# Memory attention of the sample rows: queries sent out in row groups, delta norm on GpSimd, two of eight row sums on ScalarE

## The chip, the cores and the metric

The kernel runs on one core of a Trainium2 chip. The metric is the device time of one launch in microseconds (us). Five engines run side by side, each with its own queue in program order, and meet by semaphores: TensorE (matmuls; PE in the profile, PEld for its weight loads), VectorE (DVE), ScalarE (ACT), GpSimd (POOL) and SyncE (SP), which issues nearly all DMAs.

## The reference

One inference step of a decoder layer for 256 prompt tokens and 8 sample rows, each row with its own caches. In float32 throughout:

```
h = rms_norm(x); one projection gives q/k/v of three branches and gate logits
branch A: sliding-window attention
branch B: gated delta rule; o_g = rms_norm(o_g, gdn_norm) * silu(z)   (per head of 128)
branch C: memory attention, 4 heads of 128:
    s = einsum('blhd,bmhd->bhlm', q, mem_k) * 128**-0.5     # m = 256 memory tokens
    p = softmax(s);  o = einsum('bhlm,bmhd->blhd', p, mem_v)
x += (sum_b sigmoid(gate_b) * (o_b @ w_branch[b])) @ w_out
x += MoE(rms_norm(x))            # 32 experts, top 4 of each row, weights from HBM
```

For the prompt the memory is one for all tokens. Each of the 8 sample rows has its own 256 memory keys and values (cache_mem_k, cache_mem_v), so its scores are 8 separate products of one query with 256 keys per head.

## The kernel before, in words

Activations lie transposed, features on the 128 partitions and 264 columns of tokens (256 prompt, 8 sample). The last work ahead of the experts runs in this order: the delta rule ends; the sample rows' states are updated; then comes the stretch that is changed; then branches 1 and 2, the output projection, the router, and the expert loop, two experts a turn.

Queues and order. Every engine's order is written out by hand. SP streams weights and caches through a ring of 12 places of 1 MB (8 for what comes ahead of the experts). A load into a place waits for the last reader of what lay there (`release`), and the loads wait in one queue: memory values (first for branch chunk 3, then chunk 7, then multiplies 2 and 4), branch weights, output weights, then expert weights, whose first loads go to spare room once `o_ready` and `gdn_stored` are signalled.

The changed stretch, sample memory attention. The memory keys lie with 128 tokens on the partitions and (half c, head h, feature d), 1024 numbers, along the columns. For each sample b of 8:

- TensorE sends the sample's query row (512 numbers) to all 128 partitions by a product whose weights, `pick8[0:8, b, :]`, are ones in row b and zero elsewhere. It goes to bank 1 or 2 (`ms_qb`). Then TensorE does chunk b of the first branch's projection (`branch(0, [b])`, 4 products of 128x128 by 264 columns, into banks 4 to 7, each reused once its merge is done).
- VectorE multiplies the keys with the query in the bank (`ms_mul`), sums each group of 128 columns into a column of `ms_T` (`ms_s`), and merges branch chunk b with its gate (`merge(0, [b])`).
- After sample 3 VectorE also scales the delta rule's output by its inverse root and gain (`norm_scale(3, ...)`, 4 instructions) and multiplies it with silu(z); this signals `o_ready`, for which the second branch waits.

The inverse roots come from ScalarE (`norm_root(3, ...)`, signal `hn_inv`), whose sums of squares are TensorE's `norm_sums(3, ...)` just ahead of the loop. Behind the loop TensorE does chunks 0 and 1 of the second branch, waits for all eight row sums, turns the scores (`ms_rows`), and softmax, value products and the rest of the branches follow. Every matmul of float32 stands as two records in the profile. ScalarE computes gate sigmoids beside the first samples; GpSimd only issues the stores of the states.

The loop on TensorE and the sum on VectorE:

```
for b in range(NB):
    if b >= 2:
        pe.wait_ge(*at("ms_mul", b - 1))
    mm(B[1 + b % 2][:, :], pick8[0:8, b, :], q_nat8[0:8, :]).then_inc(sem("ms_qb"), 1)
    branch(0, [b])
...
v.reduce_sum(ms_T4[:, :, b, :], mk_prod.rearrange("p (c h) d -> p c h d", c=2), AX).then_inc(sem("ms_s"), 1)
```

Of the kernel before, what the change touches and what calls it, by code (L numbers as in the profile page):

```python
# [22 lines left out]
ALU = mybir.AluOpType  # L23
ACT = mybir.ActivationFunctionType
AX = mybir.AxisListType.X

P = 128
# [3 lines left out]
NB = 8  # L31
T = NP_TOK + NB
# [4 lines left out]
HD_M, H_M, MEM = 128, 4, 256  # L37
# [48 lines left out]
def inverse_out(s, c):  # L86
# [3 lines left out]
    if INVERSE[s][3][0] == "copy":  # L90
# [30 lines left out]
    "dve_delta": [("gd_cum_evac", 1), ("gd_small", 1), ("gd_min", 1), ("gd_dec", 2), ("gd_at", 2), ("gd_qk_done", 2),  # L121
                  ("inv", 2 * len(INVERSE) - INV_COPIES), ("gd_s1_evac", 1), ("gd_r", 1), ("gdn_state_ready", 1), ("gs_kq", 1),
                  ("gs_v", 1)],
    "dve_memory": [("ms_q", 1), ("o_ready", 1), ("ms_m", 1), ("ms_p", 1), ("ms_pT", 1), ("ms_done", 1)],
    "dve_router": [("x1", 8), ("sqT", 1), ("rs_ready", 1), ("top", 1), ("sel", 1), ("gate_ready", 1), ("pick_0", 2), ("sel_rows", 1),
                   ("more", 1), ("hot", 1), ("items_ready", 1)],
}
# [13 lines left out]
def build_program(nc, ctx, A, O):  # L141
# [8 lines left out]
    def sem(name):  # L150

        if name not in where:
            return handle(name)
        chain, i = where[name]
        signalled[name] = signalled.get(name, 0) + 1
        for before_it, count in CHAINS[chain][:i]:
            assert signalled.get(before_it, 0) == count, (name, before_it)
        assert signalled[name] <= CHAINS[chain][i][1], name
        return handle(chain)

    def at(name, n):

        if name not in where:
            return handle(name), n + (name in PRIMED)
        chain, i = where[name]
        return handle(chain), sum(count for _, count in CHAINS[chain][:i]) + n
# [20 lines left out]
    def cols(region, a, n):  # L187
        return region[:, a:a + n]

    def grid(v, n):  # L190
        return v.rearrange("p (k n) -> p k n", n=n)


    ident, ones, tri_strict = take(P), take(P), take(P)
# [26 lines left out]
    cv_flat, zT_flat, qm_flat = take(12 * T), take(4 * T), take(4 * T)  # L221
    cv, zT, qm = grid(cv_flat, T), grid(zT_flat, T), grid(qm_flat, T)
    int_tmp, prm = cols(zT_flat, 0, 3 * P).bitcast(I32), cols(zT_flat, 3 * P, P)
    region_cv = arena[:, at_cv:at_cv + 20 * T]
    G_flat = take(KD * T)
# [196 lines left out]
    gs_sq = cols(region_q, 320, 64).rearrange("p (n c) -> p n c", c=2)  # L422
    gs_by_row = cols(Kn_flat, 0, 1024)

    pick8 = grid(Kn_flat, P)
    q_nat8 = cols(Vm_flat, 0, 512)
    ms_T = cols(Vm_flat, 512, 64)
    ms = cols(Vm_flat, 576, NP_TOK)
    ms_pT = cols(Vm_flat, 832, 64)
    mk_prod = grid(cols(G_flat, 0, 1024), P)  # L430
    ms_pv = grid(cols(G_flat, 1024, 1024), 512)

    mT = grid(cols(cv_flat, 0, KD * T), T)
# [50 lines left out]
    def bc(v, n):  # L484

        return v.unsqueeze(len(v.shape)).broadcast_to([*v.shape, n])

    def mid(v, n):

        return v.unsqueeze(1).broadcast_to([v.shape[0], n, v.shape[1]])  # L490
# [89 lines left out]
    def _(pool):  # L580
# [55 lines left out]
        def store(dst, src):  # L636
            pool.dma_start(dst, src).then_inc(sem("stored"), 16)
            n_store[0] += 1
# [25 lines left out]
        pool.wait_ge(*at("gs_state_ready", 8))  # L664
        for j in range(2):
            store(O["gdn_s"][0].rearrange("b h k v -> k (b h) v")[:, 16 * j:16 * j + 16, :], s_out3[:, 16 * j:16 * j + 16, :])
        pool.wait_ge(*at("stored", 16 * n_store[0]))
        pool.nop().then_inc(sem("gdn_stored"), 1)

# [11 lines left out]
    def _(pe):  # L681
        def mm(out, lhsT, rhs, start=True, stop=True):
            return nc.tensor.matmul(out, lhsT, rhs, start=start, stop=stop, skip_group_check=True)  # L683

        def tr(out, in_):
            n = in_.shape[0]
            return nc.tensor.transpose(out, in_, ident[0:n, 0:n])  # L687
# [74 lines left out]
        def branch(j, chunks=range(8)):  # L762

            for d in chunks:
                i = PC_BR[BRANCHES[j]] + d // 4
                has_landed(pe, i)
                w = grid(slot(i), 512)
                m = 8 * j + d
                if m >= 4:
                    pe.wait_ge(*at("merged", m - 3))  # L770
                for c in range(4):
                    ins = mm(B[4 + m % 4][:, 0:T], w[:, c, P * (d % 4):P * (d % 4) + P], oT[:, 4 * BRANCHES[j] + c, :],
                             start=(c == 0), stop=(c == 3))
                ins.then_inc(sem("branch"), 1)
# [319 lines left out]

        pe.wait_ge(*at("gs_state_ready", 8))
        for h in range(H_M):
            ins = tr(B[0][0:NB, P * h:P * h + P], qm[:, h, 2 * P:T])
        ins.then_inc(sem("ms_q_ps"), 1)

        norm_sums(3, ones, sq3)  # L1100
        pe.wait_ge(*at("hn_rt", 21))
        pe.wait_ge(*at("ms_q", 1))
        for b in range(NB):
            if b >= 2:
                pe.wait_ge(*at("ms_mul", b - 1))
            mm(B[1 + b % 2][:, :], pick8[0:8, b, :], q_nat8[0:8, :]).then_inc(sem("ms_qb"), 1)
            branch(0, [b])

        pe.wait_ge(*at("o_ready", 1))
        branch(1, [0, 1])  # L1110
        pe.wait_ge(*at("late_out", 28))
        pe.wait_ge(*at("ms_s", 8))
        for c in range(2):
            ins = tr(B[0][0:32, P * c:P * c + P], ms_T[:, 32 * c:32 * c + 32])
        ins.then_inc(sem("ms_rows"), 1)
# [287 lines left out]
    def _(act):  # L1403
# [221 lines left out]
        gate_sigmoids(1)  # L1625
        gate_sigmoids(2)

        act.wait_ge(*at("ms_m", 1))
        fn(ms[0:32, :], ms[0:32, :], ACT.Exp, bias=stat[0:32, 1:2], scale=HD_M ** -0.5,
           accum_out=stat[0:32, 2:3]).then_inc(sem("ms_e"), 1)  # L1630
# [124 lines left out]
    def _(dve):  # L1755
        v = nc.vector

        def step(ins):
            link(dve, "dve_step", ins)

        def norm_scale(s, dst, gains):

            dve.wait_ge(*at("hn_inv", s + 1))
            for i in range(HN[s]):
                v.scalar_tensor_tensor(dst(i), dst(i), gains(i), rt[:, i, :], ALU.mult, ALU.mult).then_inc(sem("hn_done"), 1)  # L1765

        def column(i):
            return colp[:, i:i + 1]
# [99 lines left out]
        norm_scale(1, lambda i: qsk[:, i, :], lambda i: column(C_QS if i < 4 else C_KS))  # L1868
        norm_scale(2, lambda i: cv[:, i, :], lambda i: HD_G ** -0.5 if i < 4 else 1.0)
        dve.wait_ge(*at("z_sg", 1))  # L1870
        step(v.tensor_tensor(zT_flat, zT_flat, G_flat[:, 0:4 * T], ALU.mult))
        dve.wait_ge(*at("dc_act", 1))
        step(v.scalar_tensor_tensor(gt0, gt0, 0.0, gt1, ALU.max, ALU.add))
        step(v.tensor_tensor(gt0, gt0, mid(alog_b, 3), ALU.mult))
# [220 lines left out]


        dve.wait_ge(*at("gd_s2", 1))
        v.tensor_copy(pick8[0:8, :, :], bc(ident[0:8, 0:8], P))
        dve.wait_ge(*at("ms_q_ps", 1))
        v.tensor_copy(q_nat8[0:8, :], B[0][0:8, :]).then_inc(sem("ms_q"), 1)  # L2100
        ms_T4 = ms_T.rearrange("p (c b h) -> p c b h", c=2, h=4)
        for b in range(NB):
            i = PC_MK + b // 2
            has_landed(dve, i)
            dve.wait_ge(*at("ms_qb", b + 1))
            kb = grid(slot(i)[:, 1024 * (b % 2):1024 * (b % 2) + 1024], 512)
            v.tensor_tensor(mk_prod.rearrange("p (c h) d -> p c (h d)", c=2), kb, mid(B[1 + b % 2][:, :], 2),
                            ALU.mult).then_inc(sem("ms_mul"), 1)
            dve.wait_ge(*at("ms_mul", b + 1))
            v.reduce_sum(ms_T4[:, :, b, :], mk_prod.rearrange("p (c h) d -> p c h d", c=2), AX).then_inc(sem("ms_s"), 1)  # L2110
            if b == 0:
                dve.wait_ge(*at("gates", 1))
            merge(0, [b])
            dve.wait_ge(*at("ms_s", b + 1))
            if b == 3:
                norm_scale(3, lambda i: oT[:, 4 + i, :], lambda i: column(C_GDN))
                dve.wait_ge(*at("hn_done", 21))
                v.tensor_tensor(oT_flat[:, 4 * T:8 * T], oT_flat[:, 4 * T:8 * T], zT_flat, ALU.mult).then_inc(sem("o_ready"), 1)
        dve.wait_ge(*at("ms_rows", 1))
        step(v.tensor_copy(ms[0:32, :], B[0][0:32, 0:256]))  # L2120
        step(v.tensor_reduce(stat[0:32, 0:1], ms[0:32, :], AX, ALU.max))
# [217 lines left out]
```

## Time and profile before

| what | value |
|---|---|
| time of three runs, median (lowest to highest) | 1396.43 us (1395.31 to 1396.91) |
| span of the profiled execution, first to last instruction | 1393.1 us |
| busy PE / PEld | 1341.2 us (96%) / 695.7 us (50%) |
| busy DVE / ACT / POOL | 434.8 us (31%) / 270.6 us (19%) / 23.5 us (2%) |
| chain that ended last, by engine | PE 74%, DMA 18%, DVE 3%, ACT 3% |
| DMA, mean over the span | 333 GB/s, 464.47 MB |

The profile is one execution, and it states a span and no time of its own; the median of the three runs lies 3.3 us above it. A busy share is an average over very different stages: from about 500 us on the DMA engines move some 425 GB/s without a break, before that they often stand idle. So the views below are those of the changed stretch and of what hangs on it. In a timeline each row gives start, duration, engine, line, operation and tiles; the bracket at the end is idle time before it and who ended it. Consecutive instructions of one kind stand as one row with their number. All matmuls carry the line of one helper (L683, turns L687), so they are told apart by shape.

### The profile page before, as it was taken

Reading aid. Unit: us, or ns where it says so; the run is one execution under the profiler, and the core shown is the slowest. Engines: PE = TensorE matmul, PEld = TensorE weight load, DVE = VectorE, ACT = ScalarE, POOL = GpSimd, SP = SyncE. Lnnn points to the kernel's source line nnn. Section 1 sums busy time; section 2 is a strip of 40 time slices with the busy share of each in tenths; the row PEclk is TensorE's granted clock in tenths of the full one; section 3 lists DMA queues with packets and bytes.
Section 4 is the critical chain, followed back from the end, with each engine's and each line's share of the span. In section 5 each row is a group of like instructions: output and inputs, shape, how many; then the busy total and the mean of one; then the engine's idle time right before and its main releaser. Section 6 shows DMA issues by size and latency. Waiting matters only on the chain.

```text
span 1393.1 us, 17602 instructions
## 1 busy us (share of the span) xinstructions
PE 1341.2 (96%) x6380; PEld 695.7 (50%) x6380; DVE 434.8 (31%) x1163; ACT 270.6 (19%) x563; POOL 23.5 (2%) x53
## 2 busy tenths in 40 slices
PE   9999999999999999999999999999999999999998
PEld 7887777896676333333433333333333333334333
DVE  3135343635832213312232122322213322133222
ACT  3313642213214111110111101111110111101111
POOL 3000000000000000000000000000000000000000
PEclk9999999999999999999999999999999999999999
DMA  9754232114597889999999999999999999999995
GB/s 301 226 181 131 85 94 89 35 61 157 203 353 302 335 331 427 424 426 426 428 427 425 428 424 426 428 426 425 425 425 427 429 424 427 425 426 429 425 426 224
DMA packets 84696, 464.47 MB, mean 333 GB/s; under 512 B 5523, under 2 KB 41469, under 8 KB 51712
## 3 DMA queue, kind: packets, MB, share of 16 engines
q1 hardware_dynamic: 82960, 458.28, 81.2%
q0 software_dynamic: 1520, 5.40, 1.2%
q8 instruction: 29, 0.48, 0.1%
q10 hardware_dynamic: 176, 0.22, 0.1%
q14 instruction: 11, 0.09, 0.0%
HBM read 459.09 MB, written 5.83 MB: 334 GB/s over the span
## 4 chain that ended last, share of the span: by engine, by line
PE 74%; DMA 18%; DVE 3%; ACT 3%; issue 1%; ACTq 0%; SPq 0%; DVEq 0%
PE bank L683 69%; DMA ring<-in_w_mlp 18%; PE bank L687 5%; ACT arena L1659 0%; ACT arena L1415 0%; ACT arena L1554 0%; DVE arena L2229 0%; ACT arena L1553 0%; DVE arena L1906 0%; ACT L1415 0%; DVE arena L1920 0%; DVE arena L1910 0%; DVE arena L2238 0%; DVE arena L2235 0%; DVE arena L1971 0%
## 5 line engine op out<-in xcount | busy, mean ns | idle before, releaser
L683 PE MATMUL bank<-ring,arena 128*64 128x512 f32 (+3 forms) x3264 | 708.9, 581 | 31.9 <-DMA ring<-in_w_mlp 21.9
L683 PEld LDWEIGHTS bank<-ring,arena 128*64 128x64 f32 (+2 forms) x3264 | 236.2, 138 | 457.3 <-issue 382.8
L683 PE MATMUL bank<-arena 128*128 128x128 f32 (+14 forms) x1260 | 299.3, 393 | 10.7 <-POOLq L588 1.7
L683 PE MATMUL bank<-arena,ring 128*128 128x264 f32 (+1 forms) x1136 | 266.7, 388 | 2.4 <-DVE arena L2094 1.0
L683 PEld LDWEIGHTS bank<-arena 128*128 128x128 f32 (+6 forms) x1260 | 170.5, 180 | 133.1 <-issue 91.3
L683 PEld LDWEIGHTS bank<-arena,ring 128*128 128x128 f32 x1136 | 210.4, 190 | 47.4 <-issue 9.9
L2217 DVE COPY arena<-bank 128x512 f32<-128x512 f32 x32 | 22.2, 692 | 530.9 <-PE bank L683 530.9
L687 PEld LDWEIGHTS bank<-arena 128*128 128x128 f32 (+6 forms) x712 | 83.8, 164 | 55.0 <-issue 47.2
L687 PE MATMUL bank<-arena 128*128 128x128 f32 (+6 forms) x712 | 104.3, 280 | 3.5 <-DVE arena L1920 1.3
L1696 ACT ACTIVATE arena<-bank 128x512 f32<-128x512 f32 x32 | 19.1, 598 | 392.3 <-PE bank L683 392.3
L1692 ACT ACTIVATE arena<-bank 64x512 f32<-64x512 f32 x63 | 37.3, 593 | 148.5 <-PE bank L683 147.8
L2229 DVE TENSOR_TENSOR arena<-bank,arena 128x512 f32<-128x512 f32 x64 | 44.1, 688 | 52.0 <-PE bank L687 52.0
L2222 DVE TENSOR_TENSOR arena<-arena,bank 128x264 f32<-128x264 f32 x120 | 50.2, 428 | 25.7 <-PE bank L683 25.1
L1687 ACT ACTIVATE arena<-arena 128x256 f32<-128x256 f32 x64 | 26.6, 416 | 122.1 <-DVE arena L2231 122.1
L1711 ACT ACTIVATE arena<-bank 128x512 f32<-128x512 f32 x30 | 18.0, 599 | 73.1 <-PE bank L683 73.1
L2238 DVE TENSOR_TENSOR arena<-arena 128x256 f32<-128x256 f32 x64 | 27.3, 427 | 7.5 <-ACT arena L1687 5.8
L2262 DVE TENSOR_SCALAR arena<-arena 128x64 f32 (+3 forms) x96 | 22.7, 302 | 20.8 <-issue 20.8
L2235 DVE SCALAR_TENSOR_TENSOR arena<-arena 128x256 f32<-128x256 f32 x64 | 27.3, 426 | 2.5
L2268 DVE TENSOR_SCALAR arena<-arena 128x64 f32 (+3 forms) x90 | 17.0, 247 | 35.0 <-issue 35.0
L1722 ACT ACTIVATE arena<-bank 128x512 f32<-128x512 f32 x30 | 16.3, 595 | 52.7 <-PE bank L687 52.7
L1765 DVE SCALAR_TENSOR_TENSOR arena<-arena 128x264 f32<-128x264 f32 x21 | 8.4, 466 | 47.3 <-ACT arena L1417 47.3
L2231 DVE TENSOR_SCALAR arena<-arena 128x256 f32<-128x256 f32 x64 | 18.9, 295 | 2.2
(329 smaller groups left out, 409.3 us busy)
## 6 DMA issues: line engine op xcount, KB each, us to landing
ring<-in_w_mlp SPq DMA_DIRECT2D x126, 2048.0 KB, 22.9
ring<-in_w_mlp SPq DMA_DIRECT2D x128, 1024.0 KB, 19.6
ring<-in_w_in SPq DMA_DIRECT2D x25, 1024.0 KB, 5.3
ring<-in_w_branch SPq DMA_DIRECT2D x6, 1024.0 KB, 10.1
ring<-in_w_mem_kv SPq DMA_DIRECT2D x4, 1024.0 KB, 21.2
ring<-in_cache_mem_k SPq DMA_DIRECT2D x4, 1024.0 KB, 5.3
ring<-in_cache_mem_v SPq DMA_DIRECT2D x4, 1024.0 KB, 6.6
ring<-in_w_out SPq DMA_DIRECT2D x4, 1024.0 KB, 9.0
```

What stands on the lines that cost most here:

```text
L683: return nc.tensor.matmul(out, lhsT, rhs, start=start, stop=stop, skip_group_check=True)
L687: return nc.tensor.transpose(out, in_, ident[0:n, 0:n])
L1687: fn(sg[half], hid[half][:, 0:256], ACT.Sigmoid, scale=ALPHA).then_inc(sem("sg"), 1)
L1692: fn(y_e[64 * u:64 * u + 64, 512 * r:512 * r + 512], B[4][64 * r:64 * r + 64, :], ACT.Copy).then_inc(sem("y_evac"), 1)
L1696: fn(h_sb[:, 0:512], B[0][:, :], ACT.Copy).then_inc(sem("h_act"), 1)
L2217: v.tensor_copy(h_sb[:, 512:1024], B[1][:, :]).then_inc(sem("h_dve"), 1)
L2222: v.tensor_tensor(xT[:, d, :], xT[:, d, :], B[5 + d % 3][:, 0:T], ALU.add).then_inc(sem("acc_done"), 1)
L2229: v.tensor_tensor(grid(t, BLK), grid(B[2 + half][:, :], BLK), bc(own, BLK), ALU.add).then_inc(sem("e_step"), 1)
L2231: v.tensor_scalar(t[:, 0:256], t[:, 0:256], LIMIT, None, ALU.min).then_inc(sem("glu"), 1)
L2235: v.scalar_tensor_tensor(t[:, 256:512], t[:, 256:512], 1.0, t[:, 0:256], ALU.add, ALU.mult).then_inc(sem("e_step"), 1)
L2238: v.tensor_tensor(act_e[:, 256 * half:256 * half + 256], t[:, 256:512], sg[half], ALU.mult).then_inc(sem("act"), 1)
L2262: ins = v.tensor_scalar(gpick[0:n, c, BLK * u:BLK * u + BLK], block_of(first)[0:n, :], expert_col(pos_n, n, c, e), expert_col(gate_n, n, c ...
```

## The change

What it does, part by part:

- Queries. In place of a turn of the 8 sample columns of each head into 8 rows, a product with 32 columns (the last 24 prompt tokens and the 8 samples) puts the rows on each of the four groups of 32 partitions. The pick weights hold, in group g, sample g (t = 0) and sample g + 4 (t = 1).
- Sending out. Two sets of four products, one from each row group of 32 partitions, write banks 0 to 3; the second set waits for the fourth multiply. The set stands ahead of chunks 0 to 4, the second ahead of chunks 5 to 7. The wait for `late_out` 28 moves ahead of the first set.
- Row sums. For samples 3 and 6 ScalarE does the sum: eight copies in place with accumulator, each over 128 columns. The products now have two buffers; a multiply waits for the sum of two samples earlier.
- Delta norm. The gain is multiplied into the gate once, early (`scalar_tensor_tensor` at line 1871). GpSimd, behind its stores, multiplies the delta output with the inverse roots and then with the gate, and signals `o_ready`.

```
+    mk_prod = [grid(cols(G_flat, 1024 * i, 1024), P) for i in range(2)]
+    ACT_SUMS = (3, 6)
...
+        pool.wait_ge(*at("z_ready", 1))
+        pool.wait_ge(*at("hn_inv", 4))
+        step(pool.tensor_tensor(oT_flat[:, 4 * T:8 * T], oT_flat[:, 4 * T:8 * T], rt.rearrange("p k n -> p (k n)")[:, 0:4 * T],
+                                ALU.mult))
+        pool.tensor_tensor(oT_flat[:, 4 * T:8 * T], oT_flat[:, 4 * T:8 * T], zT_flat, ALU.mult).then_inc(sem("o_ready"), 1)
         pool.wait_ge(*at("stored", 16 * n_store[0]))
...
         for h in range(H_M):
-            ins = tr(B[0][0:NB, P * h:P * h + P], qm[:, h, 2 * P:T])
+            for g in range(4):
+                ins = mm(B[0][32 * g:32 * g + 32, P * h:P * h + P], qm[:, h, T - 32:T], ident)
...
-        for b in range(NB):
-            if b >= 2:
-                pe.wait_ge(*at("ms_mul", b - 1))
-            mm(B[1 + b % 2][:, :], pick8[0:8, b, :], q_nat8[0:8, :]).then_inc(sem("ms_qb"), 1)
-            branch(0, [b])
+        pe.wait_ge(*at("late_out", 28))
+        def queries_to_all(t):
+            if t:
+                pe.wait_ge(*at("ms_mul", 4))
+            for g in range(4):
+                mm(B[g][:, :], q_pick[32 * g:32 * g + 32, t, :], q_rows[32 * g:32 * g + 32, :]).then_inc(sem("ms_qb"), 1)
+        queries_to_all(0)
+        branch(0, range(0, 5))
+        queries_to_all(1)
+        branch(0, range(5, 8))
...
-        pe.wait_ge(*at("ms_s", 8))
+        pe.wait_ge(*at("ms_s", 6))
+        pe.wait_ge(*at("ms_s_act", 2))
...
+        for b in ACT_SUMS:
+            act.wait_ge(*at("ms_mul", b + 1))
+            for c in range(2):
+                for h in range(H_M):
+                    prod = mk_prod[b % 2][:, 4 * c + h, :]
+                    a = 32 * c + 4 * b + h
+                    ins = fn(prod, prod, ACT.Copy, accum_out=ms_T[:, a:a + 1])
+            ins.then_inc(sem("ms_s_act"), 1)
...
-        v.tensor_copy(pick8[0:8, :, :], bc(ident[0:8, 0:8], P))
+        for g in range(4):
+            a = 32 * g
+            v.tensor_copy(q_pick[a:a + 32, :, :], bc(ident[a:a + 32, a + 24 + g:a + 29 + g:4], P))
...
+            if b - 2 in ACT_SUMS:
+                dve.wait_ge(*at("ms_s_act", ACT_SUMS.index(b - 2) + 1))
+            elif b >= 2:
+                dve.wait_ge(*at("ms_s", sum(i not in ACT_SUMS for i in range(b - 1))))
...
-            if b == 3:
-                norm_scale(3, lambda i: oT[:, 4 + i, :], lambda i: column(C_GDN))
-                dve.wait_ge(*at("hn_done", 21))
-                v.tensor_tensor(oT_flat[:, 4 * T:8 * T], oT_flat[:, 4 * T:8 * T], zT_flat, ALU.mult).then_inc(sem("o_ready"), 1)
```

## Rows read from the trace of the kernel before

**Rows 1.** Chain of waits in time order: start, us, engine, tile, line, instructions.
```profile
346.80 27.93 PE bank L683 x96
...
387.36 17.89 PE bank L683 x80
...
692.46 24.17 DMA ring<-in_w_mlp
```
**Rows 2.** Waits of SP's queue, whole span: us in total, times, longest.
```profile
SPq L517 <- PE bank L683: 777.0, 246, 20.2
```
**Rows 3.** Windows: length, busy PE, PEld, DVE, ACT, POOL; PEclk, DMA share, GB/s.
```profile
348.03:373.44 25.41, 25.41 (x89) 15.62 (x90) 24.42 (x29) 7.49 (x6) 0.00 (x0) 1.00 0.39 136
445.00:455.00 10.00, 8.73 (x46) 4.10 (x47) 4.58 (x18) 6.46 (x10) 0.00 (x0) 1.00 0.05 14
```
**Rows 4.** Timeline of TensorE, 346 to 375 us: start, duration, then as explained above.
```profile
346.80 1.12 PE L683 MATMUL bank<-arena 8*128 8x512 f32 x2 [1.17 <-ACT arena L1415]
347.85 2.05 PE L683 MATMUL bank<-arena,ring 128*128 128x264 f32 x8
...
369.10 5.63 PE L683 MATMUL bank<-arena,ring 128*128 128x264 f32 x24
374.57 0.38 PE L687 MATMUL bank<-arena 128*32 128x128 f32 x2
```
**Rows 5.** Timeline of VectorE, 342 to 374 us.
```profile
342.34 0.68 DVE L2098 COPY arena<-arena 8x1024 f32<-8x1024 f32 x1
343.88 0.68 DVE L2100 COPY arena<-bank 8x512 f32<-8x512 f32 x1 [0.87 <-PE bank L687]
348.03 1.22 DVE L2107 TENSOR_TENSOR arena<-ring,bank 128x1024 f32<-128x1024 f32 x1 [3.47 <-PE bank L683]
...
359.89 1.70 DVE L1765 SCALAR_TENSOR_TENSOR arena<-arena 128x264 f32<-128x264 f32 x4
...
362.80 1.22 DVE L2107 TENSOR_TENSOR arena<-ring,bank 128x1024 f32<-128x1024 f32 x1
...
365.53 1.21 DVE L2107 TENSOR_TENSOR arena<-ring,bank 128x1024 f32<-128x1024 f32 x1
366.77 1.22 DVE L2110 TENSOR_REDUCE arena<-arena 128x8 f32<-128x1024 f32 x1
...
368.25 1.21 DVE L2107 TENSOR_TENSOR arena<-ring,bank 128x1024 f32<-128x1024 f32 x1
...
372.22 1.22 DVE L2110 TENSOR_REDUCE arena<-arena 128x8 f32<-128x1024 f32 x1
```
**Rows 6.** Timeline of TensorE: products in column groups, then in row groups.
```profile
321.20 1.96 PE L683 MATMUL bank<-ring,arena 128*32 128x128 f32 x64 [0.62 <-DVE arena L2050]
...
336.39 2.00 PE L683 MATMUL bank<-arena 32*128 32x512 f32 x14
338.32 2.05 PE L683 MATMUL bank<-arena,ring 128*128 128x264 f32 x8
```
**Rows 7.** Timeline of ScalarE: exponentials with accumulator, then the changed stretch.
```profile
201.79 0.39 ACT L1553 ACTIVATE arena<-arena 128x128 f32<-128x128 f32 x1
202.08 0.19 ACT L1553 ACTIVATION_READ_ACCUMULATOR arena<-arena 128x1 f32 x1
202.17 0.49 ACT L1554 ACTIVATE arena<-arena 128x256 f32<-128x256 f32 x1
...
348.06 1.09 ACT L1417 ACTIVATE arena<-arena 128x1056 f32<-128x1056 f32 x1
...
354.29 1.28 ACT L1629 ACT_TABLE_LOAD   x1
```
**Rows 8.** Instruction groups of GpSimd by form: busy us, mean ns, idle before.
```profile
L674 POOL TENSOR_SCALAR arena<-arena 128x128 f32<-128x128 f32 x3 | 1.6, 545 | 0.0
...
L609 POOL CAST arena<-arena 128x384 f32<-128x384 int32 x1 | 0.5, 508 | 0.1
```
**Rows 9.** Timeline of SP's queue: issues of the memory values.
```profile
359.04 13.61 SPq L502 DMA_DIRECT2D ring<-in_cache_mem_v  x4
```

More of the change, by code:

```diff
@@ L123 @@
                   ("gs_v", 1)],
-    "dve_memory": [("ms_q", 1), ("o_ready", 1), ("ms_m", 1), ("ms_p", 1), ("ms_pT", 1), ("ms_done", 1)],
+    "dve_memory": [("ms_q", 1), ("ms_m", 1), ("ms_p", 1), ("ms_pT", 1), ("ms_done", 1)],
     "dve_router": [("x1", 8), ("sqT", 1), ("rs_ready", 1), ("top", 1), ("sel", 1), ("gate_ready", 1), ("pick_0", 2), ("sel_rows", 1),
@@ L423, in build_program @@
     gs_by_row = cols(Kn_flat, 0, 1024)
-    pick8 = grid(Kn_flat, P)
-    q_nat8 = cols(Vm_flat, 0, 512)
+    q_pick = grid(cols(Kn_flat, 0, 2 * P), P)
+    q_rows = cols(Vm_flat, 0, 512)
     ms_T = cols(Vm_flat, 512, 64)
@@ L429, in build_program @@
     ms_pT = cols(Vm_flat, 832, 64)
-    mk_prod = grid(cols(G_flat, 0, 1024), P)
+    mk_prod = [grid(cols(G_flat, 1024 * i, 1024), P) for i in range(2)]
+    ACT_SUMS = (3, 6)
     ms_pv = grid(cols(G_flat, 1024, 1024), 512)
@@ L1102, in _ @@
         pe.wait_ge(*at("ms_q", 1))
-        for b in range(NB):
-            if b >= 2:
-                pe.wait_ge(*at("ms_mul", b - 1))
-            mm(B[1 + b % 2][:, :], pick8[0:8, b, :], q_nat8[0:8, :]).then_inc(sem("ms_qb"), 1)
-            branch(0, [b])
+        pe.wait_ge(*at("late_out", 28))
[8 more added lines that the diff above has]
+        branch(0, range(5, 8))
         pe.wait_ge(*at("o_ready", 1))
         branch(1, [0, 1])
-        pe.wait_ge(*at("late_out", 28))
-        pe.wait_ge(*at("ms_s", 8))
+        pe.wait_ge(*at("ms_s", 6))
+        pe.wait_ge(*at("ms_s_act", 2))
         for c in range(2):
@@ L1870, in _ @@
         dve.wait_ge(*at("z_sg", 1))
-        step(v.tensor_tensor(zT_flat, zT_flat, G_flat[:, 0:4 * T], ALU.mult))
+        v.scalar_tensor_tensor(zT_flat, zT_flat, column(C_GDN), G_flat[:, 0:4 * T], ALU.mult, ALU.mult).then_inc(sem("z_ready"), 1)
         dve.wait_ge(*at("dc_act", 1))
@@ L2097, in _ @@
         dve.wait_ge(*at("gd_s2", 1))
-        v.tensor_copy(pick8[0:8, :, :], bc(ident[0:8, 0:8], P))
+        for g in range(4):
+            a = 32 * g
+            v.tensor_copy(q_pick[a:a + 32, :, :], bc(ident[a:a + 32, a + 24 + g:a + 29 + g:4], P))
         dve.wait_ge(*at("ms_q_ps", 1))
-        v.tensor_copy(q_nat8[0:8, :], B[0][0:8, :]).then_inc(sem("ms_q"), 1)
+        v.tensor_copy(q_rows, B[0][:, :]).then_inc(sem("ms_q"), 1)
         ms_T4 = ms_T.rearrange("p (c b h) -> p c b h", c=2, h=4)
@@ L2106, in _ @@
             kb = grid(slot(i)[:, 1024 * (b % 2):1024 * (b % 2) + 1024], 512)
-            v.tensor_tensor(mk_prod.rearrange("p (c h) d -> p c (h d)", c=2), kb, mid(B[1 + b % 2][:, :], 2),
+            prod = mk_prod[b % 2]
+            if b - 2 in ACT_SUMS:
+                dve.wait_ge(*at("ms_s_act", ACT_SUMS.index(b - 2) + 1))
+            elif b >= 2:
+                dve.wait_ge(*at("ms_s", sum(i not in ACT_SUMS for i in range(b - 1))))
+            v.tensor_tensor(prod.rearrange("p (c h) d -> p c (h d)", c=2), kb, mid(B[b % 4][:, :], 2),
                             ALU.mult).then_inc(sem("ms_mul"), 1)
-            dve.wait_ge(*at("ms_mul", b + 1))
-            v.reduce_sum(ms_T4[:, :, b, :], mk_prod.rearrange("p (c h) d -> p c h d", c=2), AX).then_inc(sem("ms_s"), 1)
+            if b not in ACT_SUMS:
+                dve.wait_ge(*at("ms_mul", b + 1))
+                v.reduce_sum(ms_T4[:, :, b, :], prod.rearrange("p (c h) d -> p c h d", c=2), AX).then_inc(sem("ms_s"), 1)
             if b == 0:
@@ L2113, in _ @@
             merge(0, [b])
-            dve.wait_ge(*at("ms_s", b + 1))
-            if b == 3:
-                norm_scale(3, lambda i: oT[:, 4 + i, :], lambda i: column(C_GDN))
-                dve.wait_ge(*at("hn_done", 21))
-                v.tensor_tensor(oT_flat[:, 4 * T:8 * T], oT_flat[:, 4 * T:8 * T], zT_flat, ALU.mult).then_inc(sem("o_ready"), 1)
         dve.wait_ge(*at("ms_rows", 1))
```

## The prediction

> **What bounds the kernel now.** I read the chain of waits first, in order of time. Through the changed stretch it is TensorE in one piece, 346.80 to 374.73 us, and TensorE again up to the last merge near 405; DMA enters it only at 692 [rows 1]. The reader is to see that no other engine owns a piece there. Behind it come the expert weights. SP's own waits say what holds them back: 246 of its loads waited for TensorE to free a ring place, 777.0 us in all [rows 2]. The stretches agree: from 445 to 455 the DMA engines are 5% busy, everything that has a place having landed, so the weight stream restarts when TensorE's first expert layer frees a place [rows 3]. Later the stream runs without a break and is the bound, but its start hangs on TensorE. So a microsecond taken from TensorE's path before 405 should come off the end one for one.
>
> Next the stretch itself. Between 348.03 and 373.44 VectorE is busy 24.42 of 25.41 us and TensorE all of it [rows 3]: two engines, both nearly full, taking turns sample by sample. TensorE's last piece before the scores are turned begins at 369.10, and the turn starts at 374.57 [rows 4]; VectorE's last row sum ends at 372.22 + 1.22 = 373.44 [rows 5]. So TensorE decides by 1.1 us, VectorE is next. The sum must therefore follow both.
>
> **The change, part by part.**
>
> *Queries.* Four turns become 16 products of 32 columns in four column groups. The same form stands in the trace: 64 matmul records, 32 products, took 1.96 us [rows 6], so 16 take 0.98. Their successor, the norm sums, may slip by that much at most; TensorE then waits 1.17 us for ScalarE's logarithms anyway [rows 4], so I cost it at nothing (without that cover: 0.98). On VectorE one pick copy of 0.68, begun at 342.34, becomes four over a quarter of the columns: between 4 x 0.17 and 4 x 0.68 us, so done between 343.0 and 345.1; the query copy behind them takes 0.68 as before [rows 5] and ends by 345.8, before 346.80. Nothing; I take the lower end, the copies being smaller than the row's.
>
> *Sending the queries out.* Eight single products go, two sets of four come. A single one costs 346.80 to 347.85, 1.05 us, to the next matmul [rows 4]. Four in four row groups: 14 records, seven products, took 336.39 to 338.32 = 1.93 us [rows 6], two rounds of 0.97. I take 1.05 for a set; if the groups did not overlap it would be 4 x 1.05 = 4.2. The set's products write banks 0 to 3, and the second set must wait for the fourth multiply. Behind that wait on TensorE stand chunks 5 to 7 of the first branch and all that follows.
>
> *VectorE.* The delta norm and its gate leave it (359.89 to 362.80, 2.91 us), and two of eight row sums (1.22 each). A sample costs 365.53 to 368.25 = 2.72 us back to back; a multiply starts 348.03 - 346.80 = 1.23 us after its product and takes 1.22; a sample without row sum costs 2.72 - 1.24 = 1.48 [rows 4, 5].
>
> *ScalarE.* Each of the two samples brings eight in-place copies of 128x128 with accumulator. The nearest row, an exponential of that shape, starts 0.38 us before the next instruction behind its accumulator read (201.79 to 202.17), so 8 x 0.387 = 3.1 us; without overlap it would be 0.39 + 0.19 = 0.58, so 4.6 us [rows 7]. I take 3.1, as that row has shape and accumulator alike. ScalarE has nothing else: its last load of a table starts at 354.29 [rows 7]. That load, 1.28 us, now falls behind the sums, 368.5 to 369.8; its user comes only after a copy, a maximum and a scaling of the turned scores on VectorE, so nothing (without that cover, up to 1.28).
>
> *GpSimd.* Its two products of 1056 columns start when the inverse roots are there, 348.06 + 1.09 = 349.2 [rows 7]. No row has a two-input product. From below, the cast of 384 columns gives 1.32 ns a column, 1.4 us; from above, 545 ns for 128 gives 4.5 us [rows 8]. By the upper end GpSimd is done at 358.2. What waits for it, chunk 0 of the second branch, comes at 364.0 (below). Hidden with 5.8 us to spare; the mark that the states are stored, queued behind them on GpSimd, is first wanted by SP's expert loads, behind all value and output loads. The Trainium skill (GPSIMD Engine Reference, section Performance versus the Vector engine) calls two-input products there about half as fast as VectorE's and gives 4497 ns for 2048 columns: an estimate of 2.3 us each here, done at 353.8, and the sum stays.
>
> *The gain in the gate.* One VectorE operation near 158 changes kind at the same size; nothing.
>
> **The sum.**
> - First set at 346.80, first multiply 348.03 as before.
> - Multiplies 1 to 3 follow at 2.72: the fourth ends 348.03 + 3 x 2.72 + 1.22 = 357.41.
> - TensorE meanwhile: set 1.05, five chunks at (374.57 - 369.10)/3 = 1.82, idle from 356.95. The second set starts at 357.45.
> - Fifth multiply at 357.45 + 1.23 = 358.68, sixth at 361.40. The sixth needs ScalarE's first sums: 357.45 + 3.1 = 360.6, in time.
> - Seventh at 364.12, done 365.34; ScalarE's second sums end at 365.4 + 3.1 = 368.5. VectorE's last row sum ends 364.12 + 1.48 + 2.48 = 368.1.
> - TensorE: second set to 358.50, chunks 5 to 7 to 363.96, two chunks of the second branch to 367.6. It waits 1.0 us, and the turn starts at 368.6.
>
> Before it was 374.57: 6.0 us less. Of 27.8 us between first product and turn, TensorE keeps 2 x 1.05 + 10 x 1.82 = 20.3 of work and gains pauses of 0.5 and 1.0; what is late next is VectorE with ScalarE's second sums behind it.
>
> What follows keeps its order. The value loads wait in SP's queue for chunks 3 and 7 of the first branch; before, the last of the four was issued at 372.65, 1.9 us before the turn [rows 9]; now the release comes at 363.96, 4.6 us before it. Branch, output and expert loads hang on TensorE and move with it. Span 1393.1 - 6.0 = 1387.1 us. The median of the runs, 1396.43, lies 3.3 us above that span; I take this as lying outside it: 1396.43 - 6.0 = 1390.4.
>
> **Rivals.**
>
> *ScalarE's sums do not overlap their reads.* At 4.6 us the first sums end at 362.05 and hold the sixth multiply by 0.65; the second end 4.7 after 365.99, at 370.7, and the turn follows at 370.8. Gain 3.8: 1392.6. For: the wait ends last in my sum. Against: eight such pairs in a row ran overlapped [rows 7].
>
> *The row groups do not overlap.* Sets of 4.2 us: the first half ends 360.1, the second set 364.3, three chunks 369.8, two more 373.4. Gain 1.2: 1395.2. Against: seven products in 1.93 us [rows 6].
>
> *The stream absorbs it.* If the weight stream were itself full from the first load on, the end would not move: 1396.4. For: DMA is in the chain from 692 [rows 1]. Against: its idle stretch at 445 to 455 [rows 3].
>
> *GpSimd stops VectorE (slower).* Both read SBUF, and no row shows them at work together. If VectorE stood still while GpSimd's two products run, from 349.2, the fourth multiply and all behind it would slip by their whole time. It decides at 6.0 us in all, 3.0 each; at the upper price, 9.0, the turn comes at 377.6: 1399.4. At 1.4 each the gain is 3.2. For: the second product's price is open. The Trainium skill (SBUF — State Buffer, section SBUF: two separate sides) says the port shared by the two is an exclusive lock, taken by VectorE only with two SBUF inputs or in a two-port mode. By that rule nothing would stop: the multiply and the merge read one bank and one SBUF tile, the row sum one tile; no run here shows it yet.
>
> **How the numbers follow.** Forecast as summed 0.74, sums without overlap 0.12, row groups 0.04, absorbed 0.05, VectorE stopped 0.05. The forecast's own range is 1389.2 to 1391.8: 0.6 for the set and sum prices, 0.8 for the spread of the three runs (1395.31 to 1396.91). With the second case: 1388.8 to 1393.6. A run of this kernel tells 0.2%, 2.8 us, from nothing. Faster: 0.74 + 0.12 = 0.86. Same: row groups and absorbed, 0.09. Slower: 0.05.
>
> **What would show it.** Right: a set of four row-group products in about 1 us; multiplies 2.72 apart; eight ScalarE copies in 3.1 us; the GpSimd products done before 364; the turn 21.8 us after the first set, before 27.8; the first expert layer (454.24 before) 6 us earlier with DMA still idle ahead of it. Wrong: multiplies above 1.3 us while GpSimd runs; TensorE waiting for GpSimd at the second branch; an expert stream that starts no earlier; a turn later than 372.

## The result, and the profile after

The median of nine runs of the changed kernel is 1390.4 us (1388.5 to 1391.5), the time that was forecast. The nine runs of the kernel before, made beside them, have the median 1396.43 us as well, but they go up to 1405.14. By these two medians the gain is the 6.0 us of the forecast. The ratio of the two kernels, which takes in all these runs, the three of before at 1399.32, 1400.99 and 1405.14 too, is 0.9942 (95% interval 0.9927 to 0.9958). On 1396.43 us that is 1388.3 us: 8.1 us less (5.9 to 10.2), 2.1 us more gain than forecast and 0.5 us under the low end of the range, 1388.8. So the direction and the mechanism came out, and the range did not hold the number. The profiled execution has a span of 1389.0 us and took 1390.8 us, so 1.8 us lies outside a span, not 3.3.

First the chain of waits of the changed kernel in time order (start, us, engine, tile, line), against [rows 1]:

```profile
360.45 1.23 DVE arena L2138
...
368.62 1.23 DVE arena L2142
...
369.89 0.40 PE bank L693 x2
...
449.39 17.59 PE bank L689 x84
...
687.61 24.53 DMA ring<-in_w_mlp
```

Before, TensorE owned the stretch in one piece. Now VectorE's merges, multiplies and row sums own its second half up to the turn at 369.89. The first expert layer, 449.39, starts 4.85 us earlier than 454.24, its row in the chain of before:

```profile
454.24 17.59 PE bank L683 x84
```

The chain's first DMA wait, 687.61, also comes 4.85 us earlier than [rows 1]. The changed stretch and the empty DMA queues ahead of the experts, as in [rows 3] (length; busy PE, PEld, DVE, ACT, POOL; PEclk, DMA share, GB/s):

```profile
349.79:369.84 20.05, 19.32 (x88) 15.14 (x88) 18.91 (x22) 11.33 (x38) 4.88 (x2) 1.00 0.57 202
440.00:450.00 10.00, 8.76 (x46) 4.08 (x47) 4.77 (x18) 6.45 (x10) 0.00 (x0) 1.00 0.05 13
```

The first row runs from the first multiply to the end of the last row sum: 20.05 us where it was 25.41, with VectorE at 18.91 and TensorE at 19.32, so both are still nearly full. The second shows DMA at 5% again, so the stream still restarts from TensorE. TensorE in this stretch, answering [rows 4, 6]:

```profile
337.98 2.00 PE L689 MATMUL bank<-arena 32*128 32x512 f32 x14
...
348.56 1.14 PE L689 MATMUL bank<-arena 32*128 32x512 f32 x8 [0.57 <-ACT arena L1430]
349.63 9.20 PE L689 MATMUL bank<-arena,ring 128*128 128x264 f32 x40
359.23 1.14 PE L689 MATMUL bank<-arena 32*128 32x512 f32 x8 [0.40 <-DVE arena L2138]
360.30 9.20 PE L689 MATMUL bank<-arena,ring 128*128 128x264 f32 x40
369.89 0.40 PE L693 MATMUL bank<-arena 128*32 128x128 f32 x2 [0.38 <-DVE arena L2142]
```

A set of four products takes 348.56 to 349.63, 1.07 us, where eight single ones took 1.05 each. TensorE pauses 0.40 us before the second set and 0.38 before the turn. From first set to turn are 21.33 us, before 27.77. VectorE, answering [rows 5]:

```profile
343.93 1.73 DVE L2124 COPY arena<-arena 32x256 f32<-32x256 f32 x4
...
349.79 1.22 DVE L2138 TENSOR_TENSOR arena<-ring,bank 128x1024 f32<-128x1024 f32 x1 [3.03 <-PE bank L689]
...
352.52 1.21 DVE L2138 TENSOR_TENSOR arena<-ring,bank 128x1024 f32<-128x1024 f32 x1
...
357.97 1.21 DVE L2138 TENSOR_TENSOR arena<-ring,bank 128x1024 f32<-128x1024 f32 x1
359.09 0.43 DVE L2115 TENSOR_TENSOR arena<-bank,ring 128x264 f32<-128x264 f32 x1
360.45 1.22 DVE L2138 TENSOR_TENSOR arena<-ring,bank 128x1024 f32<-128x1024 f32 x1 [0.93 <-issue]
...
368.62 1.22 DVE L2142 TENSOR_REDUCE arena<-arena 128x8 f32<-128x1024 f32 x1
```

The multiplies are 2.73 us apart (349.79 to 352.52), the fourth sample has no sum, and VectorE stands idle for 0.93 us. The profile puts that down to "issue"; the multiply behind it starts 1.22 us after the second set, as the first one starts 1.23 us after the first, so it is a wait for that set. ScalarE's sums, answering [rows 7], and GpSimd's two products, answering [rows 8]:

```profile
359.21 0.31 ACT L1649 ACTIVATE arena<-arena 128x128 f32<-128x128 f32 x1 [3.18 <-DVE arena L2138]
...
359.52 0.29 ACT L1649 ACTIVATE arena<-arena 128x128 f32<-128x128 f32 x1
...
369.41 0.19 ACT L1649 ACTIVATION_READ_ACCUMULATOR arena<-arena 128x1 f32 x1
369.61 1.28 ACT L1653 ACT_TABLE_LOAD   x1
371.39 0.51 ACT L1653 ACTIVATE arena<-arena 32x256 f32<-32x256 f32 x1 [0.49 <-DVE arena L2149]
```
```profile
351.06 2.43 POOL L670 TENSOR_TENSOR arena<-arena 128x1056 f32<-128x1056 f32 x1 [4.35 <-ACT arena L1432]
353.57 2.44 POOL L672 TENSOR_TENSOR arena<-arena 128x1056 f32<-128x1056 f32 x1
```

The copies start some 0.3 us apart (359.21, 359.52); eight with their reads run from 359.21 to about 361.66. ScalarE's last read ends at 369.60, VectorE's last sum at 369.84, and the turn follows VectorE. The table load still ends before VectorE hands the scaled scores over: the exponential waits 0.49 us for VectorE. GpSimd is done at 356.01.

### The profile page after: what moved, and what is told of

It reads as the page before. It is cut to its first block, busy times and chain, and to the rows that moved or that the text cites. A ratio compares the mean times of both kernels' runs of the same rounds, so it can differ in the third digit from the quotient of the medians.

```text
span 1389.0 us, 17686 instructions
## 1 busy us (share of the span) xinstructions
PE 1335.7 (96%) x6408; PEld 695.2 (50%) x6408; DVE 430.2 (31%) x1159; ACT 275.4 (20%) x595; POOL 28.4 (2%) x55
## 4 chain that ended last, share of the span: by engine, by line
PE 51%; DMA 20%; DVE 2%; issue 0%; ACT 0%; SPq 0%; DVEq 0%
PE bank L689 48%; DMA ring<-in_w_mlp 20%; PE bank L693 3%; DVE arena L2138 0%; DVE arena L2256 0%; DVE arena L2262 0%; DVE arena L2265 0%; ACT arena L1683 0%; DVE arena L2258 0%; DVE arena L2142 0%; ACT L1677 0%; DVE arena L2115 0%; DVE arena L2213 0%; DVE arena L2259 0%; DVE arena L2203 0%
## 5 line engine op out<-in xcount | busy, mean ns | idle before, releaser
L689 PE MATMUL bank<-arena 128*128 128x128 f32 (+14 forms) x1292 | 293.5, 390 | 10.5 <-POOLq L589 1.7
L689 PEld LDWEIGHTS bank<-arena 128*128 128x128 f32 (+7 forms) x1292 | 169.4, 178 | 131.5 <-issue 89.4
L693 PEld LDWEIGHTS bank<-arena 128*128 128x128 f32 (+5 forms) x708 | 83.3, 164 | 55.9 <-issue 47.2
L693 PE MATMUL bank<-arena 128*128 128x128 f32 (+5 forms) x708 | 103.6, 280 | 4.4 <-DVE arena L1944 1.3
```

## The experiments

Each is the changed kernel but for the edit shown (the first: the kernel before), timed in alternation with the kernel before unless a single run is named. "Set to turn" is the time from TensorE's first query product to the turn of the scores.

**The delta norm alone.** In the kernel before only the norm goes to GpSimd and the gain into the gate.

```
# kernel before
+        pool.tensor_tensor(... inverse roots ...); pool.tensor_tensor(... zT_flat ...).then_inc(sem("o_ready"), 1)
-            if b == 3:
-                norm_scale(3, ...); v.tensor_tensor(... zT_flat ...).then_inc(sem("o_ready"), 1)
```

> The kernel before with one part of the change: the delta norm and its gate on GpSimd. Queries go out sample by sample, all eight row sums are VectorE's. Two engines in turns (my theory): TensorE decided before, with 27.77 us from the first query product to the turn of the scores, none of it idle; taking 2.9 us from VectorE changes nothing there: 27.8 us, time within 0.5 us of before. VectorE alone decides (rival): the 2.9 us come off, 24.9 us, time 2.9 us less. GpSimd stops VectorE (rival): multiplies beside GpSimd's two products are longer than 1.22 us.

Measured: ratio 1.0008 (0.9989 to 1.0026), 1396.19 us; set to turn 375.94 - 348.18 = 27.76. Taking 2.91 us from VectorE gives nothing while TensorE decides. TensorE's timeline of this kernel shows why: behind each single product come its chunk and the next product, without a pause, for all eight samples.

```profile
348.18 1.12 PE L688 MATMUL bank<-arena 8*128 8x512 f32 x2 [1.16 <-ACT arena L1420]
349.23 2.05 PE L688 MATMUL bank<-arena,ring 128*128 128x264 f32 x8
...
370.48 5.63 PE L688 MATMUL bank<-arena,ring 128*128 128x264 f32 x24
375.94 0.38 PE L692 MATMUL bank<-arena 128*32 128x128 f32 x2
```

**The row groups alone.** Delta norm back on VectorE, all eight row sums there too.

```
-    ACT_SUMS = (3, 6)
+    ACT_SUMS = ()
...
+            if b == 3:
+                norm_scale(3, ...); v.tensor_tensor(... zT_flat ...).then_inc(sem("o_ready"), 1)
```

> The changed kernel with its query part alone: two sets of four products from row groups, while the delta norm is VectorE's again, after sample 3, and VectorE does all eight row sums. Two engines in turns: VectorE now decides; 1.23 to the first multiply, four samples of 2.72, the norm 2.91, three samples of 2.72, and 2.48 to the end of the last sum: 25.7 us to the turn, 2.1 less than before. TensorE's products alone decide (rival): 27.77 less six products of 1.05: 21.5 us, 6.3 less. Start of the program (rival to the step of the sum that failed): the first set starts up to 2 us earlier or later than in another execution, whatever the kernel, so single spans differ by that much and medians don't.

Measured: set to turn 380.22 - 354.49 = 25.73, so 2.0 us less than before; ratio 0.9994 (0.9977 to 1.0012), 1395.69 us. TensorE now waits for VectorE, and behind its longest pause its clock falls. Its timeline, and a window behind the turn (columns as above):

```profile
380.22 0.61 PE L688 MATMUL bank<-arena 128*32 128x128 f32 x2 [2.99 <-DVE arena L2136]
380.62 4.96 PE L684 MATMUL bank<-arena,ring 128*128 128x264 f32 x16
```
```profile
380.00:382.00 2.00, 1.78 (x6) 1.41 (x7) 1.57 (x6) 0.07 (x1) 0.00 (x0) 0.50 1.03 398
```

After a pause of 2.99 us the granted clock is 0.50, the lower of the two levels (1.2 GHz), and the next 16 chunk records take 4.96 us; at full clock 16 such records take 3.74 (377.61 below). So 1.2 of the 2.0 us go back at once. The rest of this execution gives back more: from the states' products, 343.90, to its end, 1402.4, are 1058.5 us, against 1393.1 - 336.39 = 1056.7 before, with the clock down again between 432 and 440 us. The ratio, whose interval holds both 0 and 2 us, can't show that; the rows can.

**Row groups and GpSimd, no sum on ScalarE.**

```
-    ACT_SUMS = (3, 6)
+    ACT_SUMS = ()
```

> The changed kernel with the row sums of samples 3 and 6 back on VectorE (queries in row groups, delta norm on GpSimd). Two engines in turns: the fifth multiply follows the fourth sample at 1.23 + 4 x 2.72 = 12.1 us, the last sum ends 3 x 2.72 + 2.48 later: turn at 22.8 us after the first set, 5.0 less than before; ScalarE's part is worth the other 1.4. TensorE decides already (rival): 21.3 us as in the changed kernel, ScalarE's sums worth nothing.

Measured: set to turn 377.38 - 354.56 = 22.82; ratio 0.9965 (0.9948 to 0.9982), 1392.32 us. From the states' products (343.98, the mark just ahead of the stretch) to the end of its execution, 1396.5, are 1052.5 us, 4.2 less than before. TensorE pauses 1.87 us before the turn, and its next 16 chunk records take 3.74 us: no fall of the clock.

```profile
343.98 2.00 PE L689 MATMUL bank<-arena 32*128 32x512 f32 x14
...
377.38 0.39 PE L693 MATMUL bank<-arena 128*32 128x128 f32 x2 [1.87 <-DVE arena L2141]
377.61 3.74 PE L689 MATMUL bank<-arena,ring 128*128 128x264 f32 x16
```

**The changed kernel again**, unaltered, beside these three.

> The changed kernel unaltered, timed again beside the others. The stretch from the first set to the turn was 21.33 us in its profile, against 27.77: 6.4 less. If that is all of the gain, the ratio comes to 1 - 6.4/1396.4 = 0.9954. If the changed kernel gains more than the stretch shows (the first measurement's 0.9942 is 8.1 us), the ratio stays near 0.994 and something outside the stretch gives 1.7 us.

Measured: 0.9953 (0.9939 to 0.9967), 1389.88 us; set to turn 374.69 - 353.35 = 21.34. The steps of the four kernels are thus 0.0, 2.0, 4.95 and 6.4 us: GpSimd alone gives nothing, and behind the row groups the same edit gives 25.73 - 22.82 = 2.91, the whole of what it took off VectorE. The ratio agrees with the stretch's 6.4 us (0.9954), so this comparison shows no gain outside it.

**GpSimd made late.** Five more products of the same size, on data that nobody reads afterwards, between the two; a single run. It asks what the chunk that waits for GpSimd costs, and whether VectorE slows down beside GpSimd.

```
+        for _ in range(5):
+            step(pool.tensor_tensor(spare_rt, spare_rt, zT_flat, ALU.mult))
         pool.tensor_tensor(... zT_flat ...).then_inc(sem("o_ready"), 1)
```

> The changed kernel with five more products of 1056 columns on GpSimd between its two, on data that nothing reads afterwards. This finds the point from which GpSimd decides. It took 2.43 us a product and was done 7.4 us after the first set; five more put its signal at 20.0 us after the first set, while TensorE reaches the second branch at 17.3. Theory (hidden until TensorE gets there): the second branch starts 20.1 us after the set, the turn 3.6 later: 23.7 us instead of 21.3. GpSimd stops VectorE (rival): the multiplies beside the products grow past 1.22 us and the fifth multiply comes later than 12 us after the first set. GpSimd slowed by VectorE (rival): its products grow past 2.5 us and the turn comes later than 24 us.

Measured: 1400.09 us, one run. GpSimd, VectorE beside it, TensorE, and the windows around the wait:

```profile
354.87 2.43 POOL L670 TENSOR_TENSOR arena<-arena 128x1056 f32<-128x1056 f32 x1 [4.35 <-ACT arena L1435]
357.38 12.49 POOL L674 TENSOR_TENSOR arena<-arena 128x1056 f32<-128x1056 f32 x5
369.95 2.42 POOL L675 TENSOR_TENSOR arena<-arena 128x1056 f32<-128x1056 f32 x1
```
```profile
368.23 1.22 DVE L2145 TENSOR_REDUCE arena<-arena 128x8 f32<-128x1024 f32 x1
...
371.18 1.21 DVE L2141 TENSOR_TENSOR arena<-ring,bank 128x1024 f32<-128x1024 f32 x1
```
```profile
372.43 5.52 PE L692 MATMUL bank<-arena,ring 128*128 128x264 f32 x16 [2.69 <-POOL arena L675]
377.79 0.38 PE L696 MATMUL bank<-arena 128*32 128x128 f32 x2
```
```profile
372.00:374.00 2.00, 1.57 (x4) 1.27 (x5) 1.95 (x3) 1.98 (x11) 0.37 (x1) 0.64 1.00 360
374.00:376.00 2.00, 2.00 (x7) 1.49 (x6) 0.00 (x0) 0.70 (x1) 0.00 (x0) 0.50 1.00 372
```

GpSimd's end, 372.37, comes 20.0 us after the first set, and TensorE's second branch starts with it, as expected. Multiply and row sum stay at 1.21 to 1.22 us beside seven GpSimd products. The turn, however, comes 25.42 us after the set, not 23.7: TensorE had paused 2.69 us, its clock falls to the lower level, and the two chunks take 5.52 us. So in this execution the wait for GpSimd cost 1.8 us beyond its length.

**The wait for the inverse roots moved behind the first set.** The set writes banks 0 to 3; the wait guards banks 4 to 7, which the sums of squares used and the chunks write next. It was run once, then timed.

```
-        pe.wait_ge(*at("hn_rt", 21))
...
         queries_to_all(0)
+        pe.wait_ge(*at("hn_rt", 21))
```

> The changed kernel with one wait of TensorE moved: the first set of query products goes ahead of the wait for ScalarE's last logarithm, which only the branch chunks behind it need. In the changed kernel TensorE waited 0.57 us there. Theory (two engines in turns, both starting from the first set): set, multiplies and turn all start 0.5 us earlier after the norm sums; 21.3 us from set to turn stay. Rival: the copy of the query rows ends last there, so less than 0.2 us comes of it.

> The changed kernel with the first set ahead of the wait for ScalarE's last logarithm, now timed. In the trace the way from the state products to the turn was 31.27 us, against 31.91 in the changed kernel and 38.18 before. If the stretch is all, the ratio to before is 1 - 6.9/1396.5 = 0.9951, some 0.5 us under the changed kernel beside it, less than these runs can tell apart.

Measured: the single run 1387.63 us; timed 0.9939 (0.9916 to 0.9961), 1388.47 us. TensorE's timeline of the single run:

```profile
336.60 2.00 PE L689 MATMUL bank<-arena 32*128 32x512 f32 x14
...
343.55 4.14 PE L689 MATMUL bank<-arena 128*32 128x128 f32 x48
...
367.87 0.39 PE L693 MATMUL bank<-arena 128*32 128x128 f32 x2 [0.39 <-DVE arena L2142]
```

The pause of 0.57 us before the set is gone (40 and 8 records stand as one row of 48), and from the states' products at 336.60 to the turn are 31.27 us, against 369.89 - 337.98 = 31.91 in the changed kernel: 0.64 us, in both executions alike (336.38 to 367.65 in the timed one). So the rival, that the copy of the query rows ends last, falls. This version has the lowest median, but the runs can't tell 0.6 us from none.

**Work for TensorE at the start.** In the changed kernel's profiled execution the states' products start at 337.98, before at 336.39: 1.59 us later, though the change touches nothing ahead of them but one gate operation. The delay arises in the first 20 us. Windows at that place, of the kernel before and of the changed one:

```profile
16.00:18.00 2.00, 2.00 (x10) 1.69 (x9) 0.00 (x0) 0.00 (x0) 0.00 (x0) 0.91 0.97 248
```
```profile
16.00:18.00 2.00, 2.00 (x6) 1.59 (x5) 0.00 (x0) 0.00 (x0) 0.00 (x0) 0.50 1.11 339
```

TensorE is busy in both, at the lower level in the second. Products whose result nobody reads were put between the turns of the prompt rows, in the changed kernel and in the one with the moved wait:

```
+        def fill(n):
+            for _ in range(n):
+                mm(B[5][:, 0:P], ones, ones)
...
             if k >= 4:
+                fill(1)
                 pe.wait_ge(*evacuated(k - 3))
...
         ins.then_inc(sem("rs_b"), 1)
+        fill(4)
```

> The changed kernel with unused 128x128 products at the start of the program: one ahead of each of the last four turns of x, four behind the products that spread the row scales. Theory: the executions differ at the start because TensorE's granted clock falls to half beside the pauses there (12 to 19 us in the changed kernel's profile, 12 to 17 in that of before); filled pauses keep it at full level, the products of 264 columns run at 0.22 us from the first on, and the median drops by 1.5 to 3 us against the changed kernel (ratio to before about 0.994). Rival: the clock falls for another reason; then the fillers only add up to 1.5 us.

> The changed kernel with both: the wait behind the first set and the fillers at the start. Theory: gains of 0.5 and 1.5 to 3 us add up, ratio to before about 0.9935. Rival: as for the fillers, about 0.9955.

Measured: 0.9942 (0.9922 to 0.9962), 1389.99 us, and 0.9944 (0.9924 to 0.9965), 1389.13 us, so nothing beside the kernels without fillers. In the first profile the products of 264 columns at the start ran at full pace (16 records in 3.74 us); in the second, with the same fillers, they took 5.11 us. There the first 12 records of turns, ahead of the first filler, already took 3.35 us, against 2.17 in the first profile, so the pace was low before a filler could hold it up; and the delta norm alone, without fillers, has 3.81 us for those 16 records. So the fillers do not ensure the full pace and gain nothing, and the theory that pauses between the turns let the clock fall at the start is not borne out; what sets it there stays open. In the first profile the clock was at the lower level later, between 192 and 202 and between 240 and 250 us, where there are no fillers.

**The changed kernel a third time**, beside the moved wait.

> The changed kernel unaltered, beside the kernel with the moved wait. If its gain is the stretch's 6.4 us, the ratio to before is 0.9954 and the three ratios scatter about it; if something else is gained, they stay near 0.994.

Measured: 0.9945 (0.9926 to 0.9964), 1389.07 us. The three ratios, 0.9942, 0.9953 and 0.9945, are thus one near 0.9954 and two near 0.994, and don't settle whether something else is gained. By chance this profiled execution meets the stretch at the time of the one before: its states' products start at 336.37, those of [rows 6] at 336.39. So its rows can be read against the forecast without a shift. TensorE, then the chain:

```profile
336.37 2.00 PE L689 MATMUL bank<-arena 32*128 32x512 f32 x14
...
346.96 1.14 PE L689 MATMUL bank<-arena 32*128 32x512 f32 x8 [0.57 <-ACT arena L1430]
...
368.29 0.39 PE L693 MATMUL bank<-arena 128*32 128x128 f32 x2 [0.39 <-DVE arena L2142]
```
```profile
447.79 17.59 PE bank L689 x84
...
686.00 25.10 DMA ring<-in_w_mlp
```

The turn is at 368.29 (before 374.57, so 6.28 us less), the first expert layer at 447.79 (before 454.24, 6.45 less), and the span is 1387.3 us against 1393.1, 5.8 less.

## Where the prediction was right, and which step failed

The step that failed is the term of the range for the spread of the runs, below; the turn, the span and what follows came out as summed.

**Right: the turn, and that the rest follows.** The forecast put the turn at 368.6 and the span at 1387.1; the execution that starts alike has 368.29 and 1387.3. As forecast, TensorE has two pauses and the turn waits for another engine; of the two that were near, VectorE decides and not ScalarE (below). The last three value loads, forecast for 363.96, are issued from 364.36 on (before from 371.18). The first expert layer comes 6.45 us earlier with the DMA queues idle ahead of it, and the stream moves with it. The kernels of the experiments gave 27.76, 25.73, 22.82 and 21.34 us from set to turn: to relieve VectorE alone gives nothing beside TensorE's load, and to relieve TensorE alone gives only what VectorE's load leaves. The rival by which the stream absorbs it falls too: in that execution the chain's first DMA wait is at 686.00, 6.46 us earlier.

**Set and multiplies: right.** 1.07 us for a set (1.05 forecast), first multiply 1.23 us behind it, spacing 2.73 (2.72), second set 10.67 us after the first (10.65). The rival without overlap of the row groups falls with the first of these.

**GpSimd: inside its bounds.** 2.43 us a product, between 1.4 and 4.5. The Trainium skill's figure for two-input products (GPSIMD Engine Reference, section Performance versus the Vector engine) had given an estimate of 2.3, and the trace agrees. The slower rival, VectorE standing still beside GpSimd, is shown wrong by the multiplies of 1.21 to 1.22 us beside seven GpSimd products. That agrees with the rule of the Trainium skill (SBUF — State Buffer, section SBUF: two separate sides) that the shared port is taken by VectorE only with two SBUF inputs or in a two-port mode. It bears out one side of it: every VectorE operation there had one SBUF input at most, and no run here sets one with two beside GpSimd.

**ScalarE's sums: mis-sized, and with them the engine that ends last.** The forecast let ScalarE's second sums decide, at 368.5, and VectorE's last sum come at 368.1. Eight take 2.45 us (359.21 to 361.66), not 3.1: the copy starts every 0.29 to 0.31 us, and the row that it was sized by was an exponential at 0.387. They do overlap their reads, so that rival falls. So ScalarE ends 0.24 us ahead of VectorE (369.60 against 369.84 in the first profile), VectorE decides, and the pause before the turn is 0.38 us in place of 1.0. With it the set to turn came out 21.33, not 21.8. Against this the first set came 0.17 us later than [rows 4] (346.96 against 346.80), with 0.57 us of idle time ahead of it where 1.17 had been: the 16 query products took up much of that cover and pushed the norm sums back. ScalarE's four logarithms begin as early as before (345.13 against 345.15) but take 1.78 us in all in place of 1.60, which is these 0.17. The two together, 0.47 less and 0.17 more, are the 0.3 us between forecast and turn. The four pick copies took 1.73 us, in the middle of their bounds and not at the lower end that was chosen; the query copy behind them still ended at 346.76, 1.8 us ahead of the set.

**Wrong, and the step that failed: the spread term of the range.** The forecast allowed "0.8 for the spread of the three runs (1395.31 to 1396.91)". That term is mis-sized: runs of one kernel here lie up to 12 us apart, and the result, 1388.3, came 0.5 us under the range's wider low end although the stretch gained what was summed. The low ends do not follow from the terms either: 0.6 and 0.8 below 1390.4 give 1389.0, not 1389.2, and for 1388.8 no term is named.

First, what the change is worth apart from the spread: in each profile, the span less the start of the states' products, which lie just ahead of the change, leaves out whatever happened earlier. For the kernel before that is 1393.1 - 336.39 = 1056.7 us, and 1056.8 with the delta norm alone; for the changed kernel 1051.0, 1050.5 and 1050.9 in its three profiles. The gain is 5.7 to 6.3 us, around the 6.0 of the sum.

Second, what lies ahead: the start of the same products goes from 336.37 to 343.98 us over all twelve profiles, and from 336.37 to 342.77 over the three of the unaltered changed kernel, so one execution is several us later than another before the change is reached. The clock's windows show a cause: stretches of some 3 to 11 us at the lower level, between 8 and 20, 192 and 208, or 236 and 256 us, in some executions and not in others. They don't show all of it: the second filler kernel's products start at 342.09 without any such window, its start having run at half pace (last section).

So the runs spread too. In all comparisons the kernel before has 71 runs, from 1393.06 to 1405.14, with the median 1396.68 and the mean 1397.60; 16 lie over 3 us above the median. The changed kernel's 26 runs have the median 1389.83 and the mean 1390.18: 6.9 us less by medians, 7.4 by means. The three ratios of the unaltered pair are 8.1, 6.6 and 7.7 us on 1396.43, with intervals of some 2 us to either side, and all of them hold the 6.0. A range around 1390.4 had to reach some 2 us down for this alone.

What stays open is whether spread is all. If all runs of a kernel are taken as one population, the scatter of the 71 and 26 runs (standard deviations of 2.6 and 2.0 us) leaves the difference of the means, by estimate, 1.0 us to either side, so 6.4 to 8.4, and the 6.0 lies just outside. The fastest runs of the two kernels are 6.5 us apart (1393.06 and 1386.53), so part of the excess sits in slow runs: of the changed kernel only 4 of 26 lie over 3 us above the median. No run shows why. That the runs of before above 1400 us are executions with stretches at the lower clock is argued, not shown, since none of them left a profile; of the 14 runs over 3 us above the median whose mean granted clock is on record, 8 have 0.998 or more, so that number does not mark them.

**Wrong: 3.3 us outside the span.** Here 1.8 us lie outside (1390.8 against 1389.0, and likewise 1389.09 against 1387.3). The profiled execution of before, 1393.1, was therefore one of about 1394.9 us, 1.5 quicker than the median; the difference of 6.0 did not depend on it.

## What to carry to other kernels

Where two engines are almost equally full and take turns, a saving on one of them is worth nothing or a part, and on both the whole: sum both engines' loads for each subset of the edits before dropping one that "gave nothing". A range for a difference of half a per cent needs the spread of many runs of both kernels; three runs within 1.6 us came from a population 12 us wide, while profiles read from a mark just ahead of the change gave its gain as 5.7 to 6.3 us, for 6.0 forecast. Size an operation by a row of the same function, not only of the same shape.

## What the runs showed of the hardware

Behind some pauses of TensorE its clock fell, so that they cost more than their length. In the changed stretch the next 16 chunk records took 3.74 us behind a pause of 1.87 us; behind pauses of 2.69 and 2.99 us the granted clock was down to 0.50 in the windows, the lower of the two levels, and such 16 records took 5.52 and 4.96 us, 1.8 and 1.2 us more. These are three pauses in three kernels, one execution each. They give no length from which on a pause costs more: in the second execution of the changed kernel (span 1393.3) the clock fell at 196 us behind pauses of 0.40, 0.60 and 0.18 us, and in its third execution the same products ran behind the same pauses at 1.00.

```profile
194.26 1.38 PE L689 MATMUL bank<-arena 64*128 64x128 f32 x8 [0.60 <-DVE arena L1930]
195.83 3.96 PE L689 MATMUL bank<-arena 64*128 64x128 f32 x16 [0.18 <-DVE arena L1930]
```

In executions that start at half pace the windows at the start show a granted clock of 1.00. In the second filler kernel 16 records of 264 columns took 5.11 us at 18.52; in the kernels with the row groups alone, with row groups and GpSimd, and with GpSimd late, the 25 records of the first turns took 6.95 us, where the kernel before took 4.60. There the durations of the products, not the clock's column, tell the level.
